# The ungated half of an up-projection with rows stationary and weight columns moving, and the down-projection five blocks behind

## The diff under test

The ungated half now has the 128 rows stationary and weight columns moving. Four blocks make a group: its 512 columns gather in one PSUM bank over eight feature tiles, two tiles per weight tile, each in three passes of split operands (the last group has two blocks and 256 columns). So the weights of the ungated half are split by ScalarE and VectorE as those of the down-projection are, and so are the rows (HX). When a group is complete, ScalarE scales it by a reciprocal root per row (`b_rows`), TensorE transposes it block by block (`b_turn`), and VectorE's product reads the transposed block in PSUM; the product of block f stands at step f + 4. VectorE's read of the ungated half (`read_b`) is gone. The down-projection stands five blocks behind instead of two, and the MLP has five buffer pairs for split weights instead of three. The bytes loaded are the same.

```diff
+DOWN_LAG = 5
+B_GROUP = 4
+B_GROUPS = [(g, min(B_GROUP, NF - g)) for g in range(0, NF, B_GROUP)]
+B_LATE = 2
...
+        if f >= DOWN_LAG:
+            one("down", f - DOWN_LAG)
+    s.extend([("down", f) for f in range(NF - DOWN_LAG, NF)])
...
-SPLIT = [n for n, s in enumerate(SLOTS) if s[0] in ("K", "V", "down")]
+SPLIT = [n for n, s in enumerate(SLOTS) if s[0] in ("K", "V", "b", "down")]
+FFN_SPLIT = SPLIT.index(LAST_VALUE) + 1
+
+
+def pair_places():
+
+    at, before, last = [], [], {}
+    for i in range(len(SPLIT)):
+        at.append(i % PAIRS if i < FFN_SPLIT else (i - FFN_SPLIT) % (PAIRS + B_LATE))
+        before.append(last.get(at[i]))
+        last[at[i]] = i
+    return at, before
...
-        FC = sbuf(two, "FC", [P, 2, OWN])
-        FB = sbuf(two, "FB", [P, 2, OWN])
+        FC = sbuf(two, "FC", [P, 2 * B_GROUP, OWN])
+        BR = sbuf(two, "BR", [P, 2, B_GROUP * P])
+        HX = sbuf(two, "HX", [P, 2, KT, OWN], f32r)
+        rst = sbuf(two, "rst", [P, 1])
+        WL = sbuf(two, "WL", [P, B_LATE, 2, 1024], f32r)
...
-        steps += add_steps(KT - 1) + add_steps(KT)
+        his, los = split_to(FFN_SPLIT + 1)
+        steps += his + los + add_steps(KT - 1) + add_steps(KT)
         for f in range(NF):
-            his, los = split_to(SPLIT.index(LAST_VALUE) + 1 + min(f + 1, NF))
+            ahead = ("down", f - DOWN_LAG + 1) if f + 1 >= DOWN_LAG else ("b", f + 1)
+            his, los = split_to(SPLIT.index(SLOTS.index(ahead)) + 1)
             steps += his
             if f == 0:
-                stream_halves([], [("norm2",)], [("read_a", 0)], [("conv", 0), ("read_b", 0)])
+                n += 2
+                steps += [("a", n - 2, 0, 0), ("b", n - 1, 0), ("norm2",), ("a", n - 2, 0, 1), ("read_a", 0)]
             else:
                 stream(("gelu", f - 1), ("read_a", f))
-                stream(("conv", f), ("read_b", f), *([("rows",)] if f == 2 else []))
+                if f % B_GROUP == 0:
+                    steps.append(("b_turn", f // B_GROUP - 1))
+                stream()
+            steps.append(("conv", f))
+            if f == 2:
+                steps.append(("rows",))
+            if f >= B_GROUP:
+                steps.append(("product", f - B_GROUP))
             steps += los
-            if f >= 2:
+            if f % B_GROUP == B_GROUP - 1 or f == NF - 1:
+                steps.append(("b_rows", f // B_GROUP))
+            if f >= DOWN_LAG:
                 stream()
-        steps.append(("gelu", NF - 1))
-        for f in range(NF - 2, NF):
+        his, los = split_to(len(SPLIT))
+        steps += [("gelu", NF - 1)] + his[:2] + los[:2]
+        his, los = his[2:], los[2:]
+        for i, f in enumerate(range(NF - DOWN_LAG, NF)):
             stream()
+            if i == 0:
+                steps += [("product", x) for x in range(NF - B_GROUP, B_GROUPS[-1][0])]
+                steps += [("b_turn", len(B_GROUPS) - 1)]
+                steps += [("product", x) for x in range(B_GROUPS[-1][0], NF)]
+            steps += his[:1] + los[:1]
+            his, los = his[1:], los[1:]
...
-                    if i >= PAIRS:
-                        act.wait_ge(*multiplied(SPLIT[i - PAIRS]))
+                    if PAIR_BEFORE[i] is not None:
+                        act.wait_ge(*multiplied(SPLIT[PAIR_BEFORE[i]]))
...
+                    act.activation(HX[:, 0, b, :], X1[:, b, HALO:Q], ACT.Copy,
+                                   scale=g_ffn[:, b:b + 1]).then_inc(r_xh, 1)
...
-                    if f >= 2:
-                        act.wait_ge(f_p, f - 1)
-                    act.activation(FC[:, f % 2, :], FA[:, f % 2, HALO:Q], ACT.Identity,
+                    if f >= 2 * B_GROUP:
+                        act.wait_ge(f_p, f - 2 * B_GROUP + 1)
+                    act.activation(FC[:, f % (2 * B_GROUP), :], FA[:, f % 2, HALO:Q], ACT.Identity,
                                    scale=conv_w[:, 2, f:f + 1], bias=conv_b[:, f:f + 1]).then_inc(f_c0, 1)
 
                 def gelu(f):
+                    c = FC[:, f % (2 * B_GROUP), :]
                     act.wait_ge(f_c2, f + 1)
-                    act.activation(FC[:, f % 2, :], FC[:, f % 2, :], ACT.Gelu).then_inc(f_g, 1)
+                    act.activation(c, c, ACT.Gelu).then_inc(f_g, 1)
+
+                def b_rows(g):
+                    act.wait_ge(f_b, sum(B_GROUPS[g]))
+                    act.wait_ge(r_rw, 1)
+                    if g >= 2:
+                        act.wait_ge(f_bt, g - 1)
+                    w = B_GROUPS[g][1] * P
+                    act.activation(BR[:, g % 2, 0:w], bank(2 * (g % 2) + 1, w), ACT.Copy,
+                                   scale=rst[:, 0:1]).then_inc(f_bs, 1)
+
+                def product(f):
...
+                def norm_x(b):
+                    dve.wait_ge(r_xh, b + 1)
+                    dve.scalar_tensor_tensor(HX[:, 1, b, :], X1[:, b, HALO:Q], g_ffn[:, b:b + 1],
+                                             HX[:, 0, b, :].bitcast(f32), ALU.mult, ALU.subtract).then_inc(r_xl, 1)
...
+                    dve.tensor_tensor(junk[:, 0:P], RS[:, 1, HALO:Q], ident[:, :], ALU.mult).then_inc(r_dg, 1)
+                    dve.wait_ge(r_dg, 1)
+                    dve.tensor_reduce(rst[:, :], junk[:, 0:P], AX.X, ALU.add).then_inc(r_rw, 1)
...
-                def read_b(f):
-                    dve.wait_ge(f_b, f + 1)
-                    if f >= 2:
-                        dve.wait_ge(f_p, f - 1)
-                    dve.tensor_tensor(FB[:, f % 2, :], bank(2 * (f % 2) + 1, OWN), RS[:, 1, HALO:Q],
-                                      ALU.mult).then_inc(f_bs, 1)
-
-                def gelu(f):
+                def product(f):
+                    g, i = divmod(f, B_GROUP)
                     dve.wait_ge(f_g, f + 1)
-                    dve.wait_ge(f_bs, f + 1)
+                    dve.wait_ge(f_bt, g + 1)
                     if f >= 2:
 
                         dve.wait_ge(f_l, f - 1)
                         dve.wait_ge(f_h, f - 1)
-                    dve.tensor_tensor(FP[:, f % 2, :], FC[:, f % 2, :], FB[:, f % 2, :], ALU.mult).then_inc(f_p, 1)
+                    dve.tensor_tensor(FP[:, f % 2, :], FC[:, f % (2 * B_GROUP), :],
+                                      PS[:, 6 + g % 2, i * P:(i + 1) * P], ALU.mult).then_inc(f_p, 1)
...
-                def up_b(n, f, half=None):
-                    w = w_view(n, KT)
+                def up_b(n, f):
+                    g, i = divmod(f, B_GROUP)
+                    each = KT // B_GROUPS[g][1]
+                    width = 1024 // each
+                    w = pair(n).rearrange("p h (k c) -> p h k c", k=each)
                     wait_weights(pe, n)
-                    if f >= 2:
-                        pe.wait_ge(f_bs, f - 1)
+                    if i == 0:
+                        if g >= 2:
+                            pe.wait_ge(f_bs, g - 1)
+                        else:
+                            pe.wait_ge(o_x, KT - 2 + g * 2)
+                    for x in range(each):
+                        k = i * each + x
+                        pe.wait_ge(r_xl, k + 1)
+                        for a, b in ((0, 0), (0, 1), (1, 0)):
+                            last = pe.matmul(bank(2 * (g % 2) + 1, width), HX[:, a, k, :], w[:, b, x, :],
+                                             start=k == 0 and a == b, stop=k == KT - 1 and a == 1)
+                    last.then_inc(f_b, 1)
+
+                def b_turn(g):
+                    pe.wait_ge(f_bs, g + 1)
+                    if g >= 2:
+                        pe.wait_ge(f_p, (g - 1) * B_GROUP)
                     else:
-                        pe.wait_ge(o_x, KT - 2 + f * 2)
-                    for k in tiles_of(half):
-                        last = pe.matmul(bank(2 * (f % 2) + 1, OWN), w[:, k, :], H2[:, k, HALO:Q],
-                                         start=k == 0, stop=k == KT - 1)
-                    if half != 0:
-                        last.then_inc(f_b, 1)
+                        pe.wait_ge(x_rd, 1)
+                    for i in range(B_GROUPS[g][1]):
+                        last = pe.transpose(PS[:, 6 + g % 2, i * P:(i + 1) * P],
+                                            BR[:, g % 2, i * P:(i + 1) * P], ident[:, :])
+                    last.then_inc(f_bt, 1)
...
-            out[n] = tiled(up, D_FF + s[1] * P)
+            first, count = B_GROUPS[s[1] // B_GROUP]
+            each = KT // count
+            k = (s[1] - first) * each * P
+            out[n] = tiled(up[k:k + each * P], D_FF + first * P, count * P)
```

More of the change, by code:

```diff
@@ L97, in weight_slots @@
         s.extend([("a", f), ("b", f)])
-        if f >= 2:
-            one("down", f - 2)
-    s.extend([("down", f) for f in range(NF - 2, NF)])
+        if f >= DOWN_LAG:
+            one("down", f - DOWN_LAG)
+    s.extend([("down", f) for f in range(NF - DOWN_LAG, NF)])
     return s
@@ L112 @@
 EARLY = 4
-SPLIT = [n for n, s in enumerate(SLOTS) if s[0] in ("K", "V", "down")]
```

(40 more changed lines are left out.)

## The program it belongs to

```python
h = rms_norm(x, norm_ffn_g[layer])
up = h @ w_ffn_up[layer]
a = causal_depthwise_conv(up[..., :D_FF], ffn_conv_w[layer], ffn_conv_b[layer])
b = up[..., D_FF:]
x = x + (jax.nn.gelu(a, approximate=False) * b) @ w_ffn_down[layer]
return rms_norm(x, norm_final_g)
```

## Where the time went without the edit

| what | us |
|---|---|
| time, median of 3 runs (lowest to highest) | 471.77 (457.15 to 471.85) |
| the profiled execution's own time | 455.46 |
| its span on the slowest core | 453.7 |
| TensorE matmuls busy in the span | 439.3 (97%) |
| VectorE busy | 235.4 (52%) |
| ScalarE busy | 183.5 (40%) |
| from 380 to 400 us: TensorE / VectorE / ScalarE busy of 20.00 | 20.00 / 11.28 / 8.34 |
| from 380 to 400 us: DMA share; GB/s; granted TensorE clock | 0.98; 311; 1.00 |

### Profiler output for the unedited kernel

The page is one execution under the profiler, slowest core; times in us unless marked ns, Lnnn a source line. Parts: engine busy times, 40 slices in busy tenths (PEclk is TensorE's granted clock), DMA queues, the critical chain, the costliest instruction groups (busy, mean ns, idle before and its releaser), DMA issues.

```text
span 453.7 us, 7978 instructions; the slowest of 8 cores (450.2 to 453.7 us)
## 1 busy us (share of the span) xinstructions
PE 439.3 (97%) x3150; PEld 406.1 (89%) x3150; DVE 235.4 (52%) x558; ACT 183.5 (40%) x377; POOL 12.1 (3%) x26
## 2 busy tenths in 40 slices
PE   6999998989999999999999999999999999999993
PEld 5789986879977899988999999999999999999992
DVE  1695714656114460266754766643217565565554
ACT  3883422313332322347344644413255434434444
POOL 1005000000000010000000000000000000000001
PEclk9999999999999999999999999999999999999998
DMA  7983040214101100210310099978999999999401
GB/s 190 332 260 105 1 140 1 94 23 163 48 0 48 46 2 1 92 63 32 125 63 0 12 308 307 342 284 248 255 339 292 281 322 304 318 314 325 163 1 46
DMA packets 21476, 71.34 MB, mean 157 GB/s; under 512 B 2424, under 2 KB 3868, under 8 KB 21440
## 3 DMA queue, kind: packets, MB, share of 16 engines
q1 hardware_dynamic: 21296, 70.58, 48.8%
q10 hardware_dynamic: 144, 0.26, 0.3%
HBM read 70.31 MB, written 0.52 MB: 156 GB/s over the span
## 4 chain that ended last, share of the span: by engine, by line
PE 80%; DVE 2%; ACT 1%; issue 1%; ACTq 0%; DVEq 0%
PE PS L1291 15%; PE PS L1272 11%; PE PS L1316 9%; PE PS L1494 9%; PE PS L1507 9%; PE PS L1528 7%; PE PS L1473 3%; PE PS L1443 3%; PE PS L1358 3%; PE PS L1431 3%; PE PS L1414 2%; PE PS L1389 2%; PE PS L1458 2%; PE PS L1306 2%; PE PS L1405 1%; PE PS L1378 1%
## 5 line engine op out<-in xcount | busy, mean ns | idle before, releaser
L1291 PE MATMUL PS<-WA,HT 128*128 128x256 f32 x768 | 97.3, 286 | 0.0
L1291 PEld LDWEIGHTS PS<-WA,HT 128*128 128x128 f32 x768 | 93.9, 192 | 1.8 <-issue 1.2
L1272 PE MATMUL PS<-HT,WA 128*128 128x512 f32 x288 | 69.5, 394 | 0.0
L1272 PEld LDWEIGHTS PS<-HT,WA 128*128 128x128 f32 x288 | 53.1, 188 | 11.6 <-issue 0.7
L1528 PE MATMUL PS<-WA,GH 128*128 128x512 f32 x132 | 35.6, 407 | 0.0
L864 DVE TENSOR_TENSOR WA<-RA,WA 128x1024 fp32r<-128x1024 f32 x20 | 24.4, 1219 | 17.1 <-ACT WA L651 17.0
L1494 PEld LDWEIGHTS PS<-H,RBW 128*128 128x128 f32 x256 | 31.0, 190 | 1.3
L1494 PE MATMUL PS<-H,RBW 128*128 128x130 f32 x256 | 31.2, 274 | 0.0
L1507 PE MATMUL PS<-H,RBW 128*128 128x128 f32 x256 | 31.2, 275 | 0.0
L651 ACT ACTIVATE WA<-RA 128x1024 fp32r<-128x1024 f32 x20 | 21.1, 1054 | 24.7 <-PE PS L1528 11.5
L1316 PE MATMUL PS<-HQ,RA 128*128 128x130 f32 x256 | 30.7, 275 | 0.0
(11 more groups left out here) (157 smaller groups left out, 655.5 us busy)
## 6 DMA issues: line engine op xcount, KB each, us to landing
RBW<-in_weights SPq DMA_DIRECT2D x72, 512.0 KB, 7.1
RA<-in_weights SPq DMA_DIRECT2D x48, 512.0 KB, 5.4
XT<-in_xt SPq DMA_DIRECT2D x7, 512.0 KB, 12.2
RA<-in_weights SPq DMA_DIRECT2D x4, 256.0 KB, 9.7
XO<-in_xt SPq DMA_DIRECT2D x1, 520.0 KB, 12.6
BT<-in_rel_win SPq DMA_DIRECT2D x1, 512.0 KB
GF<-in_norm_final_g SPq DMA_DIRECT2D x1, 512.0 KB, 8.2
out_y<-ZR SPq DMA_DIRECT2D x2, 256.0 KB, 2.2
```

Source lines behind the costliest of these rows:

```text
L1272: last = pe.matmul(bank(groups[g][4]), w[:, i, k, :], HT[:, j, k, c * 512:(c + 1) * 512], start=k == 0 and i == j, stop=k == KT - 1 and i ...
L1291: last = pe.matmul(PS[:, groups[g][4], x * 256:(x + 1) * 256], HT[:, j, 4 * kh + k, kt * P:(kt + 1) * P], w[:, i, k, :], start=kh == 0 and ...
```

## On the chip

Run time stayed within half a per cent, up by 0.47%.

Over 20 runs of each kernel the median went from 470.03 us to 464.89 us, but the ratio of like to like is 1.0047 (95% interval 1.0028 to 1.0067): the change costs 0.5%, about 2.1 us, and lies well inside 2%. Many executions of either kernel show a lower granted clock on some die in the stretch ahead of the MLP and are 15 us or more longer; the ratio leaves them out, the medians mix them in other shares, and the MLP itself was at granted clock 1.00 in every trace used here. The profiled execution took 457.08 us, against 455.46 before.

The account below looks back on a forecast made before the run. VectorE was taken to bound 17 blocks, 5.0 us against TensorE's 4.7. About 2 us lost there, 1.5 regained early and 2 to 4 lost late made 2 to 5 above the profiled 455.46: about 458, range 449 to 473.

Parts of the forecast that it names:

- The sum and its base: Whole kernel: 2 to 5 us added to the profiled execution's 455.46, about 458, no change within 2% (chance 0.74).
- TensorE's block becomes about 4.7: TensorE's steady MLP block: falls from 4.9 us to about 4.7, saving 3 to 6 us over 22 blocks.
- VectorE's block is 5.0 and becomes the bound in 17 blocks: 17 MLP blocks: VectorE's 5.0 us per block exceeds TensorE's 4.7, costing about 2 us against the old 4.9.
- Five early blocks gain back about 1.5: Start of the MLP: five blocks without a down product each save 0.3 us, about 1.5 in all.
- Five down products late, behind four products and the last splits, cost about 2 to 4: End of the MLP: five delayed down products follow four products and the last splits, adding about 2 to 4 us.
- ScalarE is late for each tap: MLP blocks: ScalarE, with a second split, delays each tap; block 5.4 us, time 466; strongest way to slower (slower: 0.17).

## Afterwards

### Why the prediction was right in its extra and wrong in its base and its terms

The main cause of the measured outcome: the change took about 5.5 us of work from TensorE, and TensorE then stood waiting for VectorE and ScalarE. The MLP went from 112.27 to 114.4 us, with 6.65 us of idle TensorE in the trace where there had been none. With VectorE's low parts of the ungated weights left out, and the last five down tiles not split, the same matmuls took 106.8 us, with 0.47 idle. The MLP is read below in three stretches of TensorE's time: the first, blocks 0 to 5; the middle, blocks 6 to 20; the last, block 21 to the end.

**The sum and its base.** The prediction added 2 to 5 us to the profiled execution's 455.46 and said no change within 2%; like runs differ by 2.1 us, ratio 1.0047. But 458 stands beside medians of 471.77 (3 runs) and 470.03 (20 runs), so as a time it reads as a gain, where the argument said a small loss. The step of the forecast that failed is the base: the extra belonged on the median, or had to be said as a difference. The range, 449 to 473, held the 464.89.

**"TensorE's block becomes about 4.7", saving 3 to 6 us: right, about 5.5.** Its block is 4.60 us plus 0.09 for transposes, from 4.98. The prediction had 4.9 for the old block, because it took the gated product at the ungated one's 1.71. With 1.79 for each float32 group of sixteen and 1.41 for each fp32r group of six both blocks close within 0.01 (2 x 1.79 + 1.41 = 4.99; 1.79 + 2 x 1.41 = 4.61). Per column (8 x 128 and 6 x 512) that is 1.75 and 0.46 ns, a factor of 3.8. The Trainium skill's page "FP8 and Floating Point Precision", section "TensorE Precision Notes", gives four passes for true FP32. The measured factor of 3.8 is near that, though the trace records two passes for each float32 product (sixteen for eight tiles).

**"VectorE's block is 5.0 and becomes the bound in 17 blocks", which was to cost 2 us: wrong.** VectorE's reads of the gated half, one per block, stand 4.65 us apart. The parts were the right ones, each mis-sized: from the read through the taps 1.51 instead of 1.59, product 0.87 instead of 0.95, two splits 2.27 instead of 2.45 (two of 1.21 are 2.42 even end to end), because durations were laid end to end, while an instruction starts about 0.08 us before the one ahead of it is recorded as done (two low parts of 1.22 together take 2.35). The Trainium skill says so on "Perfetto Trace Analysis", section "Optimizing Scalar/DVE Operations": the write acknowledgement in a profiled instruction's latency overlaps with the next instruction. The trace agrees with the overlap, at these 0.08 us. So in the middle TensorE stays the bound: with the low parts of the ungated weights left out the 15 blocks took 70.43 us, with them 70.56. The middle, 15 of the 17 blocks, gained 4.0 us where the prediction had the 17 lose 2. Against the old block as measured, 4.98, even a block of 5.0 would have cost only 17 x 0.02 = 0.3 us.

**"Five early blocks gain back about 1.5": wrong sign.** The first stretch took 27.2 us, before 29.7; three down products of 1.48 us each moved from it to the end, so with them it lost 1.9. The prediction compared only what each block costs TensorE. But the early blocks, short on TensorE without a down product, leave little time for the split of the next block's tile, and that split stands in VectorE's order behind the taps and the norm's work. Three ungated products waited 1.53, 0.66 and 0.60 us for it; with the low parts left out the stretch fell by 2.85 us. Whether their order alone could save as much here was not tried.

**"Five down products late, behind four products and the last splits, cost about 2 to 4": right in kind, short in size.** The last stretch went from 7.95 to 16.6 us, 4.2 more than the three down products that moved into it explain. Without the splits of those five tiles the stretch fell by 4.5 us, with all products and the last transposes in place. Most of it was order: with each tile split between the last products, its low part between a product and that product's low part, and all work kept, it fell by 3.3 and the MLP took 111.1 us, below the 112.27 of before. The lateness alone costs little: in the kernel before, with down products five blocks behind, the MLP took 112.8, 0.5 more.

**"ScalarE is late for each tap", the way to 466: did not come.** In a middle block VectorE waits 0.57 us for ScalarE's tap, as it did before (0.56).

The extra of 2 to 5 us held by luck: the middle came out 6 us better than its term, the early blocks 3.4 worse, the last 0.2 to 2.2 worse, and most of these errors cancel. The stretches tell that; the total doesn't.

### What to carry to other kernels

When work moves from a full engine to one with slack, count that slack at the start and at the end of the loop too: here the middle gained 4.0 us, and the fill and the drain gave back 6; at the drain most of that was the order of one in-order engine's work. Read an engine's block from start to start, not as a sum of durations, and put independent work (here a weight tile's split) into each round trip to another engine. A down-stream product that runs late takes its preparation along; prepare it between the last products, not before and behind them.

### What the runs showed of the hardware

How long a matmul group takes from start to start depends on its neighbour: the gated float32 group, unchanged, takes 1.79 us from start to start before another float32 group and 1.71 before an fp32r one, and the down group 1.48 behind a float32 group and 1.41 behind an fp32r one. So a part of the saving appears beside the group that was changed. Why the starts shift was not tried.
